# Depthwise convolution taps: from four lags in four bands to two lags in two bands, rows without DMA, tap weights on GpSimd

## What was changed

Two lags of 64 channels replace four lags of 32. The gated product is written by VectorE straight into `rep`, each half of the channels on its own, and ScalarE copies it, moved by one position, to the other half of the partitions; the small DMAs are gone. `rep` holds all eight tiles. GpSimd makes the tap weights, two products of 1024 elements for each partition and tile, in a ring of four tiles. Part of the splitting of the next chunks is moved ahead of the product.

```diff
-SHIFTS = 4
-BAND = P // SHIFTS
-TAP_STEPS = -(-CONV_W // SHIFTS)
-REPS = 4
-REP_W = TM + SHIFTS * (TAP_STEPS - 1)
+LAGS = 2
+BAND = P // LAGS
+TAP_STEPS = -(-CONV_W // LAGS)
+TAP_SLOTS = 4
+REP_W = TM + CONV_W - 1
...
-    tap_w = over("tap_w", [P, KT, TAP_STEPS * SHIFTS, BAND])
+    tap_w = over("tap_w", [P, TAP_SLOTS, LAGS, TAP_STEPS, BAND])
-    rep = over("rep", [P, REPS, SHIFTS, REP_W])
+    rep = over("rep", [P, KT, LAGS, REP_W])
... SyncE
-        for c in range(KT):
-            loads(chunks["conv_gate", 0].number + 2 * (c + 7))
...
-            if c >= REPS:
-                sp.wait_ge(taps_full, c - REPS + 1)
-            sp.wait_ge(glu_ok, c + 1)
-            for lag in range(SHIFTS):
-                for g in range(SHIFTS):
-                    dst, src = rep_parts(c, lag, g)
-                    sp.dma_start(dst, src).then_inc(rep_in[c % REPS], 16)
         loads(len(ordered))
... TensorE
-                    pe.wait_ge(tap_w_ok, c + 1)
-                    pe.wait_ge(rep_in[c % REPS], 16 * SHIFTS * SHIFTS * (c // REPS + 1))
+                    pe.wait_ge(tap_w_ok, LAGS * (c + 1))
+                    pe.wait_ge(rep_ok, LAGS * (c + 1))
                     bank(TAP_BANK[c % 2], (conv_ok, c + 1))
                     for j in range(TAP_STEPS):
-                        at = SHIFTS * (TAP_STEPS - 1 - j)
-                        for g in range(SHIFTS):
-                            last = nc.tensor.matmul(taps_sum(c)[g * BAND:(g + 1) * BAND], tap_w[:, c, j * SHIFTS + g, :],
-                                                    rep[:, c % REPS, g, at:at + TM], start=(j == 0), stop=(j == TAP_STEPS - 1))
+                        at = LAGS * (TAP_STEPS - 1 - j)
+                        for g in range(LAGS):
+                            last = nc.tensor.matmul(taps_sum(c)[g * BAND:(g + 1) * BAND], tap_w[:, c % TAP_SLOTS, g, j, :],
+                                                    rep[:, c, g, at:at + TM], start=(j == 0), stop=(j == TAP_STEPS - 1))
...
+    def lag_rows(g, lag):
+        half_ = (g + lag) % LAGS
+        return slice(half_ * BAND, (half_ + 1) * BAND)
... ScalarE, for each tile c
+                    upto(conv_ahead(c, 3) - 1, act)
                     act.wait_ge(sum_done, STEP["conv_gate", c] + 1)
...
                     upto(conv_ahead(c, 3), act)
+                    for g in range(LAGS):
+                        act.wait_ge(glu_ok, LAGS * c + g + 1)
+                        nc.scalar.copy(rep[lag_rows(g, 1), c, g, 1:REP_W], rep[lag_rows(g, 0), c, g, 0:REP_W - 1]).then_inc(rep_ok, 1)
... VectorE
-                    nc.vector.scalar_tensor_tensor(out=conv_x[:, c, :], in0=sum_f[:, (2 * c + 1) % 4, :],
-                                                   scalar=col("conv_b_in", c), in1=silu_f[:, c % 2, :],
-                                                   op0=ALU.add, op1=ALU.mult).then_inc(glu_ok, 1)
+                    for g in range(LAGS):
+                        rows = lag_rows(g, 0)
+                        nc.vector.scalar_tensor_tensor(out=rep[rows, c, g, :], in0=sum_f[rows, (2 * c + 1) % 4, 0:REP_W],
+                                                       scalar=col("conv_b_in", c)[rows], in1=silu_f[rows, c % 2, 0:REP_W],
+                                                       op0=ALU.add, op1=ALU.mult).then_inc(glu_ok, 1)
...
-                for c in range(3):
-                    tap_weights(c)
-                for c in range(3):
-                    sums(c)
-                    tap_weights(3 + c)
-                    glu(c)
-                    upto(conv_ahead(c, 3), dve)
-                for c in range(3, KT):
+                for c in range(KT):
                     sums(c)
-                    if c + 3 < KT:
-                        tap_weights(c + 3)
+                    upto(conv_ahead(c, 3) - 1, dve)
                     glu(c)
                     upto(conv_ahead(c, 3), dve)
-                    convolved(c - 3)
+                    if c >= 3:
+                        convolved(c - 3)
... GpSimd, between norm_casts(1) and norm_casts(2), for each tile c
+        def tap_weights(c):
+            if c == 0:
+                pool.wait_ge(tap_cols_ok, 2 * LAGS + 2)
+                pool.wait_ge(band_ok, LAGS)
+            if c >= TAP_SLOTS:
+                pool.wait_ge(taps_full, c - TAP_SLOTS + 1)
+            shape = [P, TAP_STEPS, BAND]
+            for g in range(LAGS):
+                nc.gpsimd.tensor_tensor(tap_w[:, c % TAP_SLOTS, g], tap_cols[:, c, g].unsqueeze(2).broadcast_to(shape),
+                                        band[:].unsqueeze(1).broadcast_to(shape), ALU.mult).then_inc(tap_w_ok, 1)
```

More of the change, by code:

```diff
@@ L205, in build @@
     table = sb("table", [P, 1])[0]
-    tap_cols = sb("tap_cols", [P, KT, TAP_STEPS, SHIFTS])[0]
+    tap_cols = sb("tap_cols", [P, KT, LAGS, TAP_STEPS])[0]
     band = sb("band", [P, BAND])[0]
@@ L292, in build @@
     rstd = over("rstd", [P, TX])
-    tap_w = over("tap_w", [P, KT, TAP_STEPS * SHIFTS, BAND])
+    tap_w = over("tap_w", [P, TAP_SLOTS, LAGS, TAP_STEPS, BAND])
     assert region[0] <= nc.sbuf_usable_end
     region[0] = x_o
-    conv_x = over("conv_x", [P, KT, TX])
     conv_y = over("conv_y", [P, KT, TM])
-    rep = over("rep", [P, REPS, SHIFTS, REP_W])
+    rep = over("rep", [P, KT, LAGS, REP_W])
     ps = nc.alloc_psum_tensor("ps", [P, 8, HALF], F32)
@@ L327, in build @@
         "ln_rstd")
-    ln_t, ln_y, ln_hi, ln_lo, ln_b, band_ok, rep_zero, tap_cols_ok, tap_w_ok, taps_full = sem(
-        "ln_t", "ln_y", "ln_hi", "ln_lo", "ln_b", "band_ok", "rep_zero", "tap_cols_ok", "tap_w_ok", "taps_full")
-    rep_in = [nc.alloc_semaphore(f"rep_in_{n}") for n in range(REPS)]
+    ln_t, ln_y, ln_hi, ln_lo, ln_b, band_ok, rep_ok, tap_cols_ok, tap_w_ok, taps_full = sem(
+        "ln_t", "ln_y", "ln_hi", "ln_lo", "ln_b", "band_ok", "rep_ok", "tap_cols_ok", "tap_w_ok", "taps_full")
     silu_ok, h_ok, h_hi, h_lo, h_last, sig_ok, glu_ok, conv_ok, out_done = sem(
@@ L483, in sync_program @@
             bias_of(u)
-        for c in range(KT):
-            loads(chunks["conv_gate", 0].number + 2 * (c + 7))
-            if c == 0:
-                sp.wait_ge(rep_zero, 1)
-            if c >= REPS:
-                sp.wait_ge(taps_full, c - REPS + 1)
-            sp.wait_ge(glu_ok, c + 1)
-            for lag in range(SHIFTS):
-                for g in range(SHIFTS):
-                    dst, src = rep_parts(c, lag, g)
-                    sp.dma_start(dst, src).then_inc(rep_in[c % REPS], 16)
         loads(len(ordered))
@@ L1196, in scalar_program @@
                         norm_shifted(2)
+                    upto(conv_ahead(c, 3) - 1, act)
                     act.wait_ge(sum_done, STEP["conv_gate", c] + 1)
                     if c >= 2:
-                        act.wait_ge(glu_ok, c - 1)
+                        act.wait_ge(glu_ok, LAGS * (c - 1))
                     nc.scalar.activation(silu_f[:, c % 2, :], sum_f[:, (2 * c) % 4, :], ACT.Sigmoid,
@@ L1282, in vector_program @@
         dve.wait_ge(const_ok, 1)
[L1283 to L1291, removed]
+        for g in range(LAGS):
+            nc.vector.tensor_copy(band[lag_rows(g, 0), :], ident[lag_rows(g, 0), lag_rows(g, 0)]).then_inc(band_ok, 1)
+            nc.vector.memset(tap_cols[lag_rows(g, 1), :, g, TAP_STEPS - 1:], 0.0).then_inc(tap_cols_ok, 1)
+            src = cols[lag_rows(g, 0), COLS["taps"][0]:COLS["taps"][0] + KT * CONV_W].rearrange("p (c j) -> p c j", j=CONV_W)
+            for lag in range(LAGS):
+                steps_ = len(range(lag, CONV_W, LAGS))
+                nc.vector.tensor_copy(tap_cols[lag_rows(g, lag), :, g, 0:steps_], src[:, :, lag::LAGS]).then_inc(tap_cols_ok, 1)
         for ty in range(2):
@@ L1519, in outputs @@
             norm(e)
[L1521 to L1528, removed]
         def convolved(c):
@@ L1550, in glu @@
                     dve.wait_ge(sig_ok, 2 * c + 2)
-                    nc.vector.scalar_tensor_tensor(out=conv_x[:, c, :], in0=sum_f[:, (2 * c + 1) % 4, :],
-                                                   scalar=col("conv_b_in", c), in1=silu_f[:, c % 2, :],
-                                                   op0=ALU.add, op1=ALU.mult).then_inc(glu_ok, 1)
-                nc.vector.memset(rep[:, :, :, 0:1], 0.0).then_inc(rep_zero, 1)
-                for c in range(3):
-                    tap_weights(c)
-                for c in range(3):
+                    for g in range(LAGS):
[3 more added lines that the diff above has]
+                                                       op0=ALU.add, op1=ALU.mult).then_inc(glu_ok, 1)
+                for g in range(LAGS):
+                    nc.vector.memset(rep[lag_rows(g, 1), :, g, 0:1], 0.0)
+                for c in range(KT):
                     sums(c)
-                    tap_weights(3 + c)
+                    upto(conv_ahead(c, 3) - 1, dve)
                     glu(c)
                     upto(conv_ahead(c, 3), dve)
-                for c in range(3, KT):
-                    sums(c)
```

(9 more changed lines are left out.)

## What the kernel has to compute

```python
def conv_module(x, w_in, b_in, dw_w, dw_b, ln_g, ln_b, w_out, b_out):
    C = w_out.shape[0]                                    # 1024 channels
    h = x @ w_in + b_in
    h = h[..., :C] * jax.nn.sigmoid(h[..., C:])           # "value" * sigmoid("gate")
    h = lax.conv_general_dilated(h, dw_w[:, None, :], window_strides=(1,),
                                 padding=[(CONV_WIDTH - 1, 0)],      # 31 taps, causal
                                 dimension_numbers=('NWC', 'WIO', 'NWC'),
                                 feature_group_count=C) + dw_b
    h = jax.nn.silu(layer_norm(h, ln_g, ln_b))
    return h @ w_out + b_out
```

## The kernel as it stood

| | before |
|---|---|
| median of 3 runs | 628.25 us |
| profiled execution, its own time | 628.46 us |
| its span (slowest core) | 626.7 us |
| spans of the 8 cores | 619.7 to 626.7 us |
| PE busy | 525.2 us (84%) |
| DVE busy | 431.7 us (69%) |
| ACT busy | 365.2 us (58%) |
| POOL busy | 76.9 us (12%) |
| taps, TensorE (L843) | first start 384.3 us, last 469.5 us |

### Profiler output for the unedited kernel

The page is one execution under the profiler, slowest core; times in us unless marked ns, Lnnn a source line. Parts: engine busy times, 40 slices in busy tenths (PEclk is TensorE's granted clock), DMA queues, the critical chain, the costliest instruction groups (busy, mean ns, idle before and its releaser), DMA issues.

```text
span 626.7 us, 12146 instructions; the slowest of 8 cores (619.7 to 626.7 us)
## 1 busy us (share of the span) xinstructions
PE 525.2 (84%) x4671; PEld 457.5 (73%) x4674; DVE 431.7 (69%) x794; ACT 365.2 (58%) x677; POOL 76.9 (12%) x124
## 2 busy tenths in 40 slices
PE   5999999798989969999899885475258799997894
PEld 4567997665757969999899784464248688887794
DVE  3653615577875788999869897522006779999696
ACT  4343325678666677887766664422107488878673
POOL 4100001410000011332200000000001012323000
PEclk8899999988979999999989987877659889999898
DMA  8952463991220767999949813343250529999651
GB/s 238 287 164 68 136 135 101 173 223 45 67 69 1 209 230 227 313 310 314 314 153 310 279 39 96 96 160 97 96 171 20 176 87 298 329 336 317 239 203 33
DMA packets 45989, 112.21 MB, mean 179 GB/s; under 512 B 5715, under 2 KB 20947, under 8 KB 45763
## 3 DMA queue, kind: packets, MB, share of 16 engines
q1 hardware_dynamic: 45184, 108.97, 55.9%
q0 software_dynamic: 640, 2.09, 1.3%
q10 hardware_dynamic: 108, 0.38, 0.2%
HBM read 108.26 MB, written 0.60 MB: 174 GB/s over the span
## 4 chain that ended last, share of the span: by engine, by line
PE 41%; DVE 29%; issue 18%; ACT 8%; DMA 3%; SPq 0%; POOL 0%; ACTq 0%; DVEq 0%
DVE w_lo L400 13%; PE ps L642 10%; PE ps L550 5%; PE ps L843 5%; PE ps L649 4%; PE ps L576 4%; ACT w_hi L391 3%; PE ps L756 3%; DVE h_f L1603 2%; PE ps L742 2%; PE ps L558 2%; DVE late_lo L400 2%; DVE sum_f L1592 2%; PE ps L582 2%; DMA w_raw<-in_x_t 1%
## 5 line engine op out<-in xcount | busy, mean ns | idle before, releaser
L400 DVE TENSOR_TENSOR w_lo<-w_raw,w_hi 128x1024 bf16<-128x1024 f32 x81 | 98.5, 1233 | 20.5 <-ACT w_hi L391 19.9
L391 ACT CAST w_hi<-w_raw 128x1024 fp32r<-128x1024 f32 (+1 forms) x85 | 86.3, 1034 | 19.3 <-PE ps L649 10.9
L400 DVE TENSOR_TENSOR w_lo<-late_raw,w_hi 128x1024 bf16<-128x1024 f32 x75 | 93.4, 1254 | 3.8 <-ACT w_hi L391 3.4
L642 PE MATMUL ps<-act_r,w_hi 128*128 128x320 f32 (+1 forms) x480 | 87.0, 322 | 4.4 <-DVE sum_f L1310 2.0
L391 ACT CAST w_hi<-late_raw 128x1024 fp32r<-128x1024 f32 x75 | 77.1, 1039 | 3.7 <-PE ps L649 3.7
L642 PEld LDWEIGHTS ps<-act_r,w_hi 128*128 128x128 f32 (+1 forms) x480 | 72.6, 191 | 6.0 <-DVE sum_f L1310 2.2
L843 PE MATMUL ps<-rep,tap_w 128*32 128x128 f32 x512 | 28.4, 413 | 46.8 <-issue 46.8
L843 PEld LDWEIGHTS ps<-rep,tap_w 128*32 128x32 f32 x512 | 25.5, 171 | 48.3 <-issue 48.3
L642 PE MATMUL ps<-act_r_m,w_hi 128*128 128x256 f32 x352 | 53.7, 294 | 1.6 <-DVE act_r_m L1472 1.5
L642 PE MATMUL ps<-h_r,w_hi 128*128 128x320 f32 (+1 forms) x304 | 48.3, 311 | 6.1 <-ACT w_hi L391 5.6
L642 PEld LDWEIGHTS ps<-h_r,w_hi 128*128 128x128 f32 x304 | 43.9, 200 | 7.1 <-ACT w_hi L391 6.5
(11 more groups left out here) (244 smaller groups left out, 1018.9 us busy)
## 6 DMA issues: line engine op xcount, KB each, us to landing
w_raw<-in_weights SPq DMA_DIRECT2D x94, 512.0 KB, 5.5
late_raw<-in_weights SPq DMA_DIRECT2D x88, 512.0 KB, 5.7
w_raw<-in_x_t SPq DMA_DIRECT2D x8, 512.0 KB, 5.8
nbias<-bias_scratch SPq DMA_DIRECT2D x6, 512.0 KB, 11.5
rep<-conv_x SPq DMA_DIRECT2D x96, 19.5 KB, 2.2
w<-in_w SPq DMA_DIRECT2D x1, 1024.0 KB, 9.7
nbias_late<-bias_scratch SPq DMA_DIRECT2D x2, 512.0 KB, 16.0
nbias<-bias_scratch SPq DMA_DIRECT2D x8, 112.0 KB, 10.9
```

The costliest lines, as they stand in the source:

```text
L391: nc.scalar.copy(out, raw).then_inc(hi_done, 1)
L400: e.tensor_tensor(lo_part(c, 0, c.cols), raw, hi_part(c, 0, c.cols), ALU.subtract).then_inc(c.lo[0], 1)
L642: nc.tensor.matmul(ps[0:m, b, 0:2 * t], hi_part(c, o_, o_ + m), x(k)[0], start=(k == 0), stop=False)
```

## Forecast, written ahead of the run

Row copies on a queue, no engine, bound the convolution stage; then TensorE remains. Start near 373 plus 54 us gives 427; GpSimd and VectorE taking turns make it 441 against 469.5: 28 us saved, 600 us, range 583 to 616.

## Timing with the edit

The edit saved 5.0% of the run time.

The median fell from 628.37 us (627.96 to 628.69, 4 runs) to 596.41 us (595.89 to 597.86, 4 runs). The ratio is 0.9495, with a 95% interval of 0.9478 to 0.9513: 32 us, 5%, faster. The profiled execution took 596.55 us; its span on the slowest core, core 3, is 594.8 us.

A forecast was written before the change was run, and what follows sets the result against it.

The forecast's parts named there:

- What the waits were, and that they go: Convolution stage: no engine limits; 16 row copies on a queue hold each 11.9 us group, and the change takes them away.
- TensorE as the new limit: Convolution stage without the copies: TensorE's projections and taps remain, 8 us a tile with projections (five), 4.5 without (three).
- The term of the taps: Taps of one tile, 64 records in two bands: 8.4 us at 1.2 GHz, 4.2 us at 2.4 GHz.
- Two bands halve what runs side by side: Taps in the convolution stage: two bands run half as much in parallel as four, which pace 64 records at 50 ns.
- The start near 373: Convolution stage: the point from which the 54 us of eight tiles are counted, giving an end near 427 us.
- GpSimd and VectorE take turns: Convolution stage: VectorE's 34 us and GpSimd's 38 us do not overlap, 72 us together, an end near 440 us.
- The sum: Convolution stage: 373 plus 54 us gives 427; with GpSimd's share the end is 441 against 469.5, 28 us saved.
- That later stages keep it: Stages after the convolution: the 28 us saved remain, as their weights are prefetched.
- The way to the other side: Convolution stage: TensorE stays at 1.2 GHz, tiles take 104 us, end at 480, time 639 us; 0.04 for slower.

## Review

### Why the prediction was right

The main cause is settled: the change is faster because the 128 small DMAs are gone. Before, each tile's 16 copies of rows left SyncE's queue one per 0.67 us; 10.8 us for the copies and 1.05 us for two loads of weights made the pace of 11.9 us a tile, and TensorE waited 46.8 us for them in eight waits. With the row copies moved to ScalarE and VectorE alone, and nothing else of the change, the kernel fell from 635.0 to 594.4 us (ratio 0.936), more than the whole change achieves (628.4 to 596.4 us on another chip, ratio 0.9495). And with two DMAs per tile put back into the changed kernel, on the same queue, with the loads of weights again behind the wait for the product, the stage took 86.3 us, as without them.

**What the waits were, and that they go.** The prediction said that no engine limits the stage and that the DMA copies leave the path. Right: TensorE's idle time right ahead of the taps is 0.0 us after.

**TensorE as the new limit.** It put a tile at 8 us with projections and 4.5 us without. Measured 7.58 and 4.06 us, so the eight tiles cost 50.1 us and not 54. The term of the taps was a little high: 4.2 us, from a pace of 131 ns at 1.2 GHz halved; the taps run at 57 ns a record at 2.4 GHz, 3.65 us a group.

**"Two bands halve what runs side by side".** Right, and dearer than it looked: at 2.4 GHz the four bands take 1.95 us a group (with the rows alone changed), the two bands 3.7 us. The 50 ns a record that the prediction read off the four bands was no figure of the full clock: they showed 3.2 to 3.6 us a group because TensorE ran at a granted clock of 0.50 to 0.59 between its waits. In TensorE's busy time for the taps two bands cost the change 11.5 us (31.4 against 19.9 us). How much of it is on the path was not isolated. A hint: with the tap weights back on VectorE the change's stage took 81.6 to 83.2 us over the eight cores, and with only the rows of the old kernel changed 77.4 to 78.8 us.

**The start near 373.** The prediction does not say what starts there. Its sum counts five tiles with their projections, and the first of these five projections started at 373.2 us; counted so, the start was right. Its first taps then fall at about 376.6 us, and they came at 380.1: VectorE's splits ahead of them took 2.5 to 2.9 us each and not 1.2, as GpSimd made ten products from 363.9 to 387.9 us.

**GpSimd and VectorE take turns.** The mechanism was right. The Trainium skill, "GPSIMD Engine Reference", section 1 "Specifications", says that GpSimd's SBUF interfaces are shared with VectorE and contended by VectorE's instructions with two SBUF inputs; the trace agrees, 1.22 us becoming 2.92 for such an instruction. But its size, 14 us on top of the tiles, came out near by luck. It was got by adding 72 us of both engines one after the other through the whole stage; the turns were taken mostly in the first 24 us of the stage, and from 397 us on TensorE set the pace again. What stood in its place are TensorE's waits before 397 us, 14.2 us in all and 10.4 us of them after 373.2 us, and some 4 us by which its matmuls took longer there, mostly at a lower granted clock. About 7 us of the 14.2 us of waits are the collisions: with four tiles' weights made earlier the stage took 78.3 and not 86.3 us, but the layer before it then ran late and the time was not better. The longest, 6.9 us, the prediction did not name: TensorE's norm matmul stands ahead of the second group of taps and waits for the first tile's output, which VectorE writes only after three more tiles' products. It does not need GpSimd: it was 9.7 us with the tap weights made by VectorE, and 11.5 us with the rows alone changed, where VectorE has more work of its own. With four tiles' weights made earlier it was 6.6 us, and GpSimd's next products still stretched a pair of VectorE's from 0.78 to 3.96 us in it. Put one tile later it split into waits of 2.7 and 2.9 us on the slowest core, and the time fell only from 596.7 to 594.4 us. How much of the 6.9 us is TensorE's order and how much VectorE's lateness stays open.

**The sum.** 46.8 us of waits went; about 12 us of others came (14.2 against 2.0 at the same place), and 3.0 us of TensorE's time in the taps (31.4 against 28.4); that leaves 32 us, against 32.8 us by which the stage became shorter. The rest, about 1 us, is TensorE's other matmuls there, 38.8 against 40.0 us busy; the granted clock of the stage rose from 0.74 to 0.92. The prediction's own sum was 373 + 54 + 14, an end at 441 and 28 us saved; measured it is 373.2 + 50.1 + 14.2 (10.4 us of waits and 3.8 us of slower matmuls), an end at 437.5 us. So its 28 us fell short by the tiles, rated 4 us too dear, while the 14 us behind them were right in size, but about half of them are the wait of 6.9 us that it did not name.

**That later stages keep it.** Right: from conv_out's first matmul to the end it is 149.0 us before, 149.9 us after.

**The way to the other side** was TensorE at 1.2 GHz throughout, with an end at 480 and a time of 639 us. Its terms add up to 477 (373 + 104), 3 us less than it says. It fell: in the steady part the granted clock is 1.00. Only the matmuls behind long waits ran slower: the taps behind the 6.9 us took 5.4 us at 0.67, and eight records of a projection behind a wait of 2.6 us took 2.2 us where others take 1.4.

### What to carry to other kernels

Count the DMAs of a step and multiply by the pace at which their queue issues them before looking at bytes: 16 copies of 19.5 KB cost 10.8 us of a queue, 2 of twice that size 1.1 us, 2 loads of 512 KB 1.05 us. Before giving VectorE's work to an idle GpSimd, look whether VectorE's two-input instructions will meet it: 16 products on GpSimd (36.7 us) cost more than the same 16 on VectorE (19.4 us), by 3.7 us of the stage. And when a bundle of changes is faster, time its parts: here one part alone, the rows without DMA, was better than the bundle (ratio 0.936 against 0.9495, each to the kernel before on its own chip).

### What the runs showed of the hardware

- Matmuls into separate column bands run side by side: 64 records of 128 columns take 1.95 us in four bands of 32 columns and 3.7 us in two of 64, both at 2.4 GHz. The Trainium skill, "TensorEngine Tiling (Array Packing)", section "Overview", lists up to 4 times for dimensions of at most 32 and up to 2 times for at most 64; the ratio of the two here, 1.9, is close to the 2 between its bounds.
- The issue of a small SBUF-to-SBUF DMA from SyncE's queue took 0.59 us by the median, and 0.67 us from one to the next over the 16 of a tile. The time did not follow the bytes: copies of twice the size (64 partitions) took 0.47 us by the median, and two loads of 512 KB 1.05 us together. What makes a small copy take 0.67 us was not tested.
- A ScalarE copy of 64 x 157 elements onto the other half of the partitions took 0.32 us, and one of 32 x 156 also 0.32 us; VectorE's copy of 32 x 156 took 0.23 us.
- GpSimd's product of 1024 elements took 1.9 us at the least and 2.9 us at the most, and VectorE's product of 64 x 158 elements, 0.38 us alone, took up to 2.0 us beside it.
